# Queue orders from a plan that models each engine's occupation, and a PE order that takes recurrence steps only when their inputs are ready

## What was changed

The planner is replaced. Every operation of ACT (`a`), DVE (`v`) and Pool (`p`) now has a line in `planned` with its engine, a duration, a slack, its ScalarE table and what it depends on; `Plan.run` simulates the three engines, one operation at a time each, and always picks the earliest due one (ready time plus slack), with 1.3 us for a change of ScalarE's table. The queues are those start orders. In PE's list, `chain` puts a recurrence step only if the plan says its inputs are done by now with a margin of 0.8 us, and else first puts steps of `work`; `work` now begins with the output projection (OP) of tile m-1. Norm steps are placed when ready by the same test. GP keeps three steps of work back instead of seven. PSUM banks are handed out in the planner, by the same ring. From the third tile on instead of the fourth (POOL_FROM 3 to 2), Pool does the qq products, the pooling windows and the gate sums (mx). The instructions themselves and their semaphores are unchanged.

```diff
-POOL_FROM = 3
+POOL_FROM = 2
+MARGIN = 0.8
+LOAD_US = 2.3
...
+def planned(kind, t, i):
...
+    if kind == "ln":
+        return "a", 0.77, 1.0, "e", [("th", t, i)]
+    if kind == "en":
+        return "a", 0.67, 0.0, "e", [("scan", t, i)]
...
+    if kind == "scan":
+        return "v", 1.1, 0.0, "", [("ln", t, i)]
...
+    if kind == "qq":
+        return ("v", 0.65, 0.5, "", [("qs", t, i), ("eb", t, i)]) if t < POOL_FROM else ("p", 1.15, 1.0, "", [("qs", t, i), ("eb", t, i)])
+    if kind == "mk":
+        return "v", 1.17, 0.0, "", [("KA", t, i)]
+    if kind == "ch":
+        return "v", 0.4, 0.0, "", [("P", t, i // 5)] + back("ch", t, i, 1, 40)
...
+    def pick(self, eng, limit):
...
+                if r <= now:
+                    _, _, slack, table = self.info[key]
+                    due, cost = r + slack, 0.0
+                    if table and table != self.table and eng == "a":
+                        if due - 1.5 + (2.5 if self.hold else 0.0) > now:
+                            continue
+                        cost = 1.3
+                    if best is None or (due + cost, key) < best[0]:
+                        best = ((due + cost, key), r, key, cost)
...
+    def inputs(self, kind, t, i, banks=True):
...
+        elif kind == "KA":
+            need = [("kb", t, i), ("qq", t, i)] + back("osb", t, i, 1)
         elif kind == "P":
-            need = c["mk"] + 1.3
+            need = [("mk", t, i)] + [("vc", t, 4 * (i // 4) + k) for k in range(4)]
         elif kind == "O":
-            need = c["ch"] + 2.1
+            need = [("ch", t, 5 * i + 3)]
...
+    def ready_by_now(self, step, margin):
+        self.run(self.now)
+        w = self.when(step, margin, step[0] not in DENSE)
+        return w is not None and w <= self.now
...
+        work = outp + down[6:] + up
...
+        def chain(kind, i, least=0, keep=0):
+
+            fill(least)
+            while work and not p.ready_by_now((kind, m, i), MARGIN) and work[0] != ("FG", m - 1, 0):
+                fill(1)
+            while len(work) > keep and not p.ready_by_now((kind, m, i), MARGIN) and (work[0] != ("FG", m - 1, 0) or p.ready_by_now(work[0], MARGIN)):
+                fill(1)
+            p.put(kind, m, i)
         if m < NT:
...
             for h in range(2, 10):
                 if h < 8:
-                    p.put("F", m, h)
-                p.put("O", m, h - 2)
+                    chain("F", h, 2 if h == 2 else 0)
+                chain("O", h - 2)
                 if h < 8:
-                    p.put("Q", m, h)
-                fill(1 if h < 8 else 2)
-                p.put("PN", m, h - 2)
+                    chain("Q", h)
+                chain("PN", h - 2, 1 if h < 8 else 2)
                 if h < 9:
-                    p.put("KA", m, h - 1)
-                    fill(2)
-                    p.put("P", m, h - 1)
+                    chain("KA", h - 1)
+                    chain("P", h - 1, 2)
...
-                fill(3)
-                p.put("XP", m, g)
-            if m == 1:
-                p.norm("N1", 2, [p.now] * 8)
-            fill(max(len(work) - 7, 0))
-            p.put("GP", m, 0)
+                chain("XP", g, (0, 2, 2, 3)[g])
+            fill(max(len(work) - 9, 0))
+            chain("GP", 0, 0, 3)
...
 def act_order():
-    o = []
...
-            for k in ("th", "qs", "thg", "ln", "sq", "rl"):
-                at(c[k], k, t, h)
...
+    o = planned_on("a")
```

More of the change, by code:

```diff
@@ L90, in units_of @@
     return [UNITS[kind].format(i)] if kind in UNITS else []
[L93 to L112, removed]
@@ L115 @@
[L115 to L132, removed]
-            need = c["mk"] + 1.3
-        elif kind == "O":
-            need = c["ch"] + 2.1
[L136 to L217, removed]
@@ L227, in norm_base, with split, down_order, groups_in_banks @@
     return sum(norm_groups(kind, u) for u in range(t))
+def split(kind, t):
+    return (kind, t) in (("N1", 0), ("N2", 0), ("N3", LAST))
+def down_order():
+    return (0, 1, 3, 4, 2, 5) + tuple(range(6, 24))
+def groups_in_banks(kind, t, i):
+    return [(kind, t, 4 * i + k) for k in range(4)] if kind in ("V", "GP") else [(kind, t, i)]
+READER = {"F": "th", "Q": "qs", "OG": "thg", "V": "vc", "XP": "xc", "GP": "yc", "GB": "tb", "BP": "mb", "GA": "ta", "BH": "ma",
+          "OP": "res", "FG": "sl", "FU": "ac", "N1": "lN1", "N2": "lN2", "N3": "lN3"}
@@ new lines, in reader, with pe_time @@
+def reader(kind, t, i):
+    return ("dd", t, i // 3) if kind == "D" else (READER[kind], t, 0 if kind[0] == "N" else i)
+def pe_time(kind, t, i):
+    n = SIZES[t]
+    col = n / 2400.0 + 0.0025
+    if kind == "V":
+        return 32 * 0.216
+    if kind in ("BP", "GP"):
+        return 4 * col
+    if kind == "D":
+        return (8, 8, 6)[i % 3] * col * (0.5 if t == LAST else 1.0)
+    if kind in ("KA", "O"):
+        return 0.45
+    if kind == "P":
+        return 0.23
+    if kind == "PN":
+        return col
+    if kind in ("N1", "N2", "N3"):
+        return col * (1 if norm_groups(kind, t) > 1 else 2)
+    return 8 * col
@@ new lines, with __init__, expect, finish @@
+class Plan:
+    LAT = 0.2
+    def __init__(self):
+        self.steps, self.start, self.done, self.now = [], {}, {}, 8.0
+        self.missing, self.follow, self.info = {}, {}, {}
+        self.ready = {"a": [], "v": [], "p": []}
+        self.free = {"a": 0.0, "v": 0.0, "p": 0.0}
+        self.table, self.hold = "t", False
+        self.pending, self.summed, self.last_norm = [], [], []
+        self.bank, self.before, self.held, self.at = {}, {}, {}, 0
+        self.mm_left = sum(norm_groups(*x) for x in NORM_MM)
+        self.units, self.landed = [], 0.0
+    def expect(self, kind, t, i, more=()):
+        key = (kind, t, i)
+        eng, dur, slack, table, before = planned(kind, t, i)
+        before = [x for x in list(before) + list(more) if x not in self.done]
+        self.info[key] = (eng, dur, slack, table)
+        self.missing[key] = [set(before), self.now if not before else 0.0]
+        for x in before:
+            self.follow.setdefault(x, []).append(key)
+        if not before:
+            self.ready[eng].append((self.now, key))
+    def finish(self, key, end):
+        self.done[key] = end
+        own = self.info[key][0] if key in self.info else None
+        for f in self.follow.pop(key, ()):
+            m = self.missing[f]
+            m[0].discard(key)
+            m[1] = max(m[1], end + (0.05 if own == self.info[f][0] else self.LAT + 0.1))
+            if not m[0]:
+                self.ready[self.info[f][0]].append((m[1], f))
+    def pick(self, eng, limit):
+        now = self.free[eng]
+        if not self.ready[eng]:
+            return None
+        now = max(now, min(r for r, _ in self.ready[eng]))
+        while now <= limit:
+            best = None
+            for r, key in self.ready[eng]:
+                if r <= now:
[7 more added lines that the diff above has]
+                        best = ((due + cost, key), r, key, cost)
+            if best:
+                return now, best
+            now = now + 0.1
+        return None
+    def run(self, limit):
+        while True:
+            first = None
+            for eng in "avp":
+                p = self.pick(eng, limit)
+                if p and p[0] <= limit and (first is None or p[0] < first[0]):
+                    first = (p[0], eng, p[1])
+            if first is None:
+                return
+            now, eng, (_, r, key, cost) = first
+            _, dur, _, table = self.info[key]
+            self.ready[eng].remove((r, key))
+            if eng == "a" and table:
+                self.table = table
+                self.hold = key[0] == "ln" or (self.hold and key[0] != "eb")
+            self.start[key] = now
+            self.free[eng] = now + dur + cost + 0.05
+            self.finish(key, now + dur + cost)
+    def inputs(self, kind, t, i, banks=True):
+        if kind in ("XP", "F", "Q", "OG", "GB", "GA"):
+            need = all_of("u", t)
+        elif kind == "V":
+            need = all_of("u", t)
+        elif kind == "GP":
+            need = all_of("pl", t, 4)
+        elif kind == "KA":
+            need = [("kb", t, i), ("qq", t, i)] + back("osb", t, i, 1)
+        elif kind == "P":
+            need = [("mk", t, i)] + [("vc", t, 4 * (i // 4) + k) for k in range(4)]
+        elif kind == "O":
+            need = [("ch", t, 5 * i + 3)]
+        elif kind == "PN":
+            need = [("sq", t, i)] + back("rl", t, i, 1)
+        elif kind == "BP":
+            need = all_of("yc", t, 4)
+        elif kind == "BH":
+            need = all_of("go", t)
+        elif kind == "OP":
+            need = all_of("mx", t)
+        elif kind in ("FG", "FU"):
+            need = all_of("u2", t)
+        elif kind == "D":
+            need = all_of("ac", t, (8, 16, NFC)[i % 3])
+        elif norm_groups(kind, t) > 1:
+            need = [("q" + kind, t, i)]
+        else:
+            need = [("s" + kind, t, 13)]
```

(236 more changed lines are left out.)

176 lines of the change are left out of this document (99 added, 77 removed).

## The program it belongs to

```
u = rmsnorm(h, norm_mix_g)
q, f, i, og, xp, ga, gb = split(u @ w_in)           # 8 heads of 128 for q f i og; xp has 512 columns
# branch A: f = lb + (1-lb) sigmoid(f); S = diag(f) S + (1-f) i^T; o = S^T silu(q), by chunks
ya = (rmsnorm_per_head(o) * sigmoid(og)) @ w_br_hgrn
# branch B: trailing means over 2, 4, 8, 16 frames minus the frame, per group of 128 channels
yb = (pool(xp) @ w_pool_grp * scale) @ w_br_pool
h = h + (sigmoid(ga) * ya + sigmoid(gb) * yb) @ w_out
u = rmsnorm(h, norm_ffn_g)
h = h + (silu(u @ w_ffn_gate) * (u @ w_ffn_up)) @ w_ffn_down     # 2816 wide
return rmsnorm(h, final_norm_g)[:, 16:]
```

## The kernel as it stood

| | |
|---|---|
| measured | 2304.62 us (2299.37 to 2529.74, three runs) |
| the profiled execution's own time | 2296.05 us |
| span of its slowest core (core 1) | 2294.4 us (all cores 2280.9 to 2294.4) |
| mean granted TensorE clock, core 1 | 0.969 |
| busy: PE | 2113.9 us, 92% |
| busy: DVE / ACT / Pool | 1032.2 / 972.0 / 564.8 us |
| chain that ended last: PE / DVE / issue / DMA / ACT / Pool | 72 / 7 / 7 / 7 / 4 / 2% |

### One profiled run, no edit

How to read it: one execution, slowest core, us unless ns; L and a number is a source line. 1 busy time by engine, 2 the same in 40 slices (tenths; PEclk the granted TensorE clock), 3 DMA queues, 4 the chain that set the end, 5 groups by cost and what they waited for, 6 DMA issues and landing times.

```text
span 2294.4 us, 38371 instructions; the slowest of 8 cores (2280.9 to 2294.4 us)
## 1 busy us (share of the span) xinstructions
PE 2113.9 (92%) x11476; PEld 1116.1 (49%) x11476; DVE 1032.2 (45%) x1756; ACT 972.0 (42%) x1459; POOL 564.8 (25%) x671
## 2 busy tenths in 40 slices
PE   6659887898899999999999999999999999999998
PEld 2324443454455544554455455545555455545556
DVE  3634453236443662366235733473247424742323
ACT  3742662246533563256325631563246333642021
POOL 4111011000021414142414241424142313311500
PEclk9869999899899999999999999999999999999999
DMA  9999579776756465656665566557655655556576
GB/s 192 210 197 210 154 165 194 175 208 157 215 164 178 143 183 175 179 145 168 192 179 147 164 196 177 148 149 205 174 161 144 210 164 166 149 172 169 176 202 209
DMA packets 232790, 405.27 MB, mean 177 GB/s; under 512 B 24208, under 2 KB 66704, under 8 KB 232592
## 3 DMA queue, kind: packets, MB, share of 16 engines
q1 hardware_dynamic: 210080, 364.55, 53.9%
q0 software_dynamic: 20880, 36.32, 11.2%
q10 hardware_dynamic: 1632, 1.94, 0.3%
HBM read 385.94 MB, written 53.08 MB: 191 GB/s over the span
## 4 chain that ended last, share of the span: by engine, by line
PE 72%; DVE 7%; issue 7%; DMA 7%; ACT 4%; POOL 2%; SPq 0%; DVEq 0%; ACTq 0%; POOLq 0%
PE psa L812 63%; PE psa L831 3%; PE psa L832 3%; DMA wsc<-wr 3%; DMA wr<-wpk 2%; DMA fa<-xT 2%; DVE fa L1257 1%; DVE fa L1148 1%; PE psa L854 1%; DVE fa L1176 1%; DVE ba L1169 1%; POOL fa L1352 1%; DVE ba L1238 1%; PE psa L871 1%; PE psa L873 1%
## 5 line engine op out<-in xcount | busy, mean ns | idle before, releaser
L812 PE MATMUL psa<-ba,wr 128*128 128x452 bf16 (+3 forms) x8556 | 1681.3, 355 | 18.2 <-DVE ba L1231 9.8
L812 PEld LDWEIGHTS psa<-ba,wr 128*128 128x128 bf16 x8556 | 835.8, 99 | 779.2 <-issue 61.3
L1245 DVE TENSOR_TENSOR ba<-psa,fa 128x452 bf16<-128x452 f32 (+1 forms) x198 | 124.8, 630 | 336.6 <-PE psa L812 300.8
L1352 POOL TENSOR_TENSOR fa<-fa 128x452 f32<-128x452 f32 x160 | 154.9, 968 | 390.8 <-DVE fa L1250 198.8
L1047 ACT ACTIVATE fa<-psa 128x452 f32<-128x452 f32 (+1 forms) x198 | 108.2, 550 | 284.9 <-PE psa L812 284.4
L1198 DVE SCALAR_TENSOR_TENSOR fa<-fa,psa 128x452 f32<-128x452 f32 (+1 forms) x144 | 90.4, 628 | 289.6 <-PE psa L812 277.3
L1042 ACT ACTIVATE fa<-psa 128x452 f32<-128x452 f32 (+1 forms) x144 | 79.0, 550 | 306.2 <-PE psa L812 306.2
L1176 DVE SCALAR_TENSOR_TENSOR fa<-fa,psa 128x128 f32<-128x128 f32 x288 | 99.1, 344 | 82.7 <-PE psa L863 64.3
L1137 POOL TENSOR_TENSOR fa<-fa 128x452 bf16<-128x452 f32 x48 | 56.3, 1174 | 304.9 <-DVE fa L1198 304.9
L1102 POOL TENSOR_TENSOR ba<-fa 128x452 bf16<-128x452 f32 x48 | 59.4, 1238 | 265.8 <-ACT fa L988 179.5
L812 PE MATMUL psa<-fa,wr 128*128 128x452 bf16 (+1 forms) x576 | 117.2, 359 | 3.1 <-DVE fa L1137 3.1
(11 more groups left out here) (91 smaller groups left out, 1880.9 us busy)
## 6 DMA issues: line engine op xcount, KB each, us to landing
wr<-wsc SPq DMA_DIRECT2D x1040, 256.0 KB, 2.8
wr<-wpk POOLq DMA_DIRECT2D x79, 256.0 KB, 15.6
wsc<-wr SPq DMA_DIRECT2D x79, 256.0 KB, 8.5
fa<-xT SPq DMA_DIRECT2D x8, 1808.0 KB, 9.8
wr<-wsc SPq DMA_DIRECT2D x72, 192.0 KB, 2.5
outT<-fa SPq DMA_DIRECT2D x7, 1808.0 KB, 9.4
fa<-wpk POOLq DMA_DIRECT2D x49, 256.0 KB, 8.7
wsc<-fa SPq DMA_DIRECT2D x49, 256.0 KB, 6.9
```

The source lines that it names most:

```text
L812: last = e.matmul(out[:, 0:b - a], lhsT=w.ap(k * 128, (k + 1) * 128), rhs=s.ap(a, b), start=start and k == 0, stop=stop and k == len(src) - 1)
L1245: e.tensor_tensor(out=ACT[i].ap(lo, n), in0=ps[BANK["FU", t, i]][:, 0:n - lo], in1=SG[i % 2].ap(lo, n), op=ALU.mult).then_inc(ac_ok, 1)
L1352: e.tensor_tensor(out=(SQB if p else SQA).ap(0, n - lo), in0=x[kc].ap(lo, n), in1=x[kc].ap(lo, n), op=ALU.mult).then_inc(ps_ok[k], 1)
```

## On the chip

Run time went down by 4.4%.

The changed kernel is faster: the ratio to the kernel before is 0.9562, with a 95% interval of 0.9532 to 0.9593, or about 101 us of 2302. The profiled execution took 2197.29 us, its slowest core 2195.8 us against 2294.4.

What follows compares the result with a forecast made beforehand. PE was taken to limit the steady part, so only its idle time could be won: 28 + 16 + 4 - 6 = 42 us off 2304.6 gave 2262 us, between 2222 and 2305.

Steps and rivals of the forecast that it cites:

- The step that failed first: From 750 to 2250 us, dense work put ahead of O was to remove some 28 of its 37 us of waits.
- The sum's 42 us: Whole kernel: 28 + 16 + 4 - 6 = 42 us to come off 2304.6 us.
- The third tile's work on Pool: Moving tile 2's work to Pool was held neutral, since neither DVE nor Pool limits there.
- New waits: Where modelled times of ACT, DVE and Pool miss real ones and in-order queues block: a cost of perhaps 6 us.
- 16 of 28.5 us: From 300 to 750 us, O waits 14.7 us and matmul norms 13.8 us; 16 us were counted as gain.
- The 4 us put on the second tile's start: In the first 200 us, where the DMA engines are full, only 4 us were counted as gain.
- The strongest way to a slower kernel: More ScalarE table changes or delayed scan log and exps: 1.3 us for each of 64 heads, 83 us, about 2345 us.
- the 2230 us: Whole kernel: the time forecast if nearly all the listed idle went.

## Afterwards

### Why the prediction was wrong

**What held.** PE limits the steady part, and the waits of O, the matmuls of a head's output, for the state updates on VectorE were what could be won there. They are gone: from 750 to 2250 us PE's waits fell from 47.2 to 4.6 us.

**The main cause.** The queues of ScalarE, VectorE and Pool, laid together with each engine's occupation, make most of the gain, above all by what they put off. With all queues new and PE's list still at its old fixed counts (the norm steps' places and Pool's share new as well) the kernel took 2216.5 us, a ratio of 0.965 to the kernel before out of the full change's 0.956. With the new PE list alone it took 2278.5 us, 0.992. With all queues new but the second and the final norm's multiplications urgent as before, it took 2263 to 2264 us: letting them wait behind the state updates is worth some 47 us. In the kernel before, four of the final norm's multiplications and other work kept VectorE busy for 5.2 us between the start of P, the matmuls that feed the state updates, and the first update; after, the update starts after 0.5 us, and the same 16 matmuls between P and O cover all of it.

**The step that failed first** put the gain on PE's list, as dense work set ahead of O, and counted 28 of O's 37 us in the steady part from that. All of it went, and the mechanism was credited to the wrong half. With the new list alone O's wait moved: at the seventh head it fell from 4.1 us to 1.3 or less, at the sixth, where there was none, it became 3.1 us, and in the tiles 3 to 7 the list alone won 13.7 us where the queues alone won 49.1 and both together 54.9. Queues that bring the state updates forward take the wait away.

**The term that was missing** is TensorE's clock. The sum counted idle time alone, but each wait of about 4 us at the seventh head's O came with a stretch at 1.2 GHz in which PE is busy and slow. Time lost to the lower clock was 47.8 us before and 16.9 after, so 30.9 of the 98.6 us; some 12 of them in the tiles 3 to 8, the rest in the tiles 0 to 2. A further 7.7 us are small restarts of 0.06 to 0.3 us, 12.9 before and 5.2 after. The stalls themselves gave 60.9 us. The sum's 42 us had no term for the first two and was 19 us short in the third. That the fall follows the wait, and not the output store near it, shows in the kernel before with the final multiplications and the store moved 10 us back (ratio 1.002): all 16 waits of 3 us or more at the norm step that now waited had a fall behind them, and 21 of 48 tiles had none, with the store in each. The Trainium skill (TensorE: Matmul & The Clock Gate, section on HAM oscillation) tells of a like pattern, waits for a DMA after which the next matmuls start at the lower clock. The trace agrees, with a wait for VectorE in place of the DMA: a granted clock of 0.52 behind a 4.1 us wait.

**The third tile's work on Pool was called neutral**, as neither engine was at its limit. With it back on VectorE the kernel took 1.006 of the changed kernel's time, with intervals that just overlap, and tile 2 took 243.4 instead of 232.8 us. PE waited there 4.9 us for ScalarE and 3.8 us for Pool, waits that the changed kernel does not have. So a low busy share did not make the move neutral; why those two operations came late is not shown.

**New waits were put at 6 us, and the norm steps were counted among the gains.** The stretch from 300 to 750 us was to give 16 of 28.5 us, from O and from norm steps placed when ready. O's 14.7 us went, but the norm steps' 13.8 became 20.4, so the two gave 8.1. The new plan takes the inputs of tiles 1 and 2 to be in SBUF at 6 us, and puts their norm steps early. PE then waited 16.9 us for tile 1's input squares (10.7 before) and 20.4 us for tile 2's (6.4 before), where ScalarE itself stood 23.1 us for the input's DMA. These are the longest waits of the changed kernel. Over the whole span PE waited 48.5 us for squares from ScalarE, against 39.3 before: the two long waits took back 20.2 us, and shorter ones gave 11.0. The 4 us put on the second tile's start were too few: that tile took 231.5 us instead of 241.5.

**The strongest way to a slower kernel** was more table loads on ScalarE. They did become more: 290 instead of 219 by the listing of the instruction groups, 91 us of 1.283 us each, more than the 1.3 us per head that was feared. The price was right, and the assumption that PE would pay it was not: from 750 us on PE waited 1.4 us for ScalarE, which is still busy for less than half of the span. No run varies the loads alone, but they are not what the gain needs: with all queues new and PE's list old there were 233, at 2216.5 us.

Together the forecast was 42 us, and about 101 were won. The range went down to 2222 us, little below the 2230 us at which nearly all the listed idle would have been gone; it left the clock out at its lower end as well.

### What to carry to other kernels

When PE waits for a link of a serial chain, first look at what the engine that makes the link was doing in that time. If it was busy with work that nobody awaits, the queue's order is the cause, and giving each operation a slack, with all in-order queues simulated together, can win more than putting filler ahead of the wait: here 3.5% against 0.8%. Be wary of moving one operation or one queue alone: here one moved group won 26 us on one core and nothing on the slowest, where it handed the wait on through a buffer to a later tile's input, and one new queue among old ones cost 4.3%. And price a wait of PE with the slow stretch behind it: here each 4 us wait of the tiles 3 to 8 cost 1.3 to 2.9 us more.

### What the runs showed that was not expected

PE's busy time is no measure of its work alone: it fell by 39.8 us with the same 11476 matmuls, as slow stretches count as busy. On the eight cores of the kernel before, 48 waits of 4.1 us in the steady tiles each had a fall of the clock with them, and of 48 waits of 2.0 us three. In between it was mixed: with the new PE list alone 33 of 48 waits of about 3 us had one, and with the final multiplications moved 17 of 48 waits of 2.1 us. So the length of one wait does not tell by itself whether the clock falls.

71 more table loads, 91 us of ScalarE's time, stood beside a span that was 98.6 us shorter. And two kernels whose VectorE is busy for the same share, 44% and 45%, take 2263 and 2216 us, from the place of sixteen operations in a tile's queue.
